# The product with v moved to the head of an attention slot

### What does this kernel compute?

```python
def band_attend(q, k, v, qpos, kpos, sinks):
    s = jnp.einsum('bnqkgd,bnskd->bnkgqs', q, k) * (HEAD_DIM ** -0.5)
    s = s - slopes * dist                       # ALiBi, one slope per head
    s = jnp.where(allowed, s, MASK_VALUE)       # own chunk of 64 and two chunks back
    m = jnp.maximum(jnp.max(s, axis=-1), sink)
    p = jnp.exp(s - m[..., None])
    denom = jnp.sum(p, axis=-1) + jnp.exp(sink - m)
    return jnp.einsum('bnkgqs,bnskd->bnqkgd', p / denom[..., None], v)

def attn_prompt(h, w_in, sinks, w_out):
    q, k, v, gate = qkv_gate(h, w_in)
    o = band_attend(...)                        # q, k, v cut into bands of the window
    return (o * jax.nn.silu(gate)) @ w_out, k[:, -WINDOW:], v[:, -WINDOW:]

x = x + gate[:, None] * y                       # both layers, then a final RMSNorm
```

### What does the change do?

In a slot the product of item c now stands first, in front of the bias of a new group ("BI", GpSimd) and the scores. The turns of item b stay behind the scores where the slot has scores, is no drained one and neither item is the sample's; elsewhere they are written down in front of "PH". As only TensorE acts on "S", "TR" and "PV", its order goes from scores, turns, product to product, scores, turns.

```diff
             first, second = [e for e in evacs if e[0] == "E1"], [e for e in evacs if e[0] == "E2"]
+            c, b = queue[0], queue[1]
             out = list(before)
+            out += [("PV", c)] if c is not None else []
             if a is not None:
                 if self.items[a]["tiles"][0] == 0 and (self.items[a]["g"], self.items[a]["hp"]) != (0, 0):
                     out.append(("BI", p, self.items[a]["g"], self.items[a]["hp"]))
                 out.append(("S", a))
-            c, b = queue[0], queue[1]
-            out += [("TR", b)] if b is not None else []
-            out += [("PV", c)] if c is not None else []
+            early = b is not None and a is not None and not drained and not self.items[a]["sample"] and not self.items[b]["sample"]
+            out += [("TR", b)] if early else []
             out += first + to_norm + second
             gate_out = [("OG", c)] if c is not None else []
             high = [("YH", c)] if c is not None else []
             low = [("PLO", b)] if b is not None else []
-            turn = [("PH", b)] if b is not None else []
+            turn = ([("PH", b)] if early else [("TR", b), ("PH", b)]) if b is not None else []
```

### What does the profiler show before the change?

The page is one execution under the profiler, slowest core; times in us unless marked ns, Lnnn a source line. Parts: engine busy times, 40 slices in busy tenths (PEclk is TensorE's granted clock), DMA queues, the critical chain, the costliest instruction groups (busy, mean ns, idle before and its releaser), DMA issues.

```text
span 1555.0 us, 26727 instructions
## 1 busy us (share of the span) xinstructions
PE 1512.8 (97%) x9517; PEld 1275.9 (82%) x9517; DVE 866.8 (56%) x2147; ACT 679.2 (44%) x1527; POOL 438.7 (28%) x410
## 2 busy tenths in 40 slices
PE   8999999999999999999999899999999999999997
PEld 6899997887778777788988897887788777878776
DVE  3556346564555555746666455665636665556652
ACT  5434433323332333235555544554535554455543
POOL 1333531212122221212322432333223333123332
PEclk9999999999999999999999999999999999999998
DMA  9878999997999799953333465334453344633323
GB/s 345 292 268 264 309 309 321 337 360 258 326 326 367 252 315 332 339 177 110 109 124 128 150 242 176 137 136 163 178 202 136 136 148 178 215 142 138 138 82 136
DMA packets 178305, 342.08 MB, mean 220 GB/s; under 512 B 32547, under 2 KB 95363, under 8 KB 177918
## 3 DMA queue, kind: packets, MB, share of 16 engines
q1 hardware_dynamic: 168958, 308.91, 57.1%
q10 hardware_dynamic: 9216, 31.46, 5.1%
HBM read 266.17 MB, written 74.35 MB: 219 GB/s over the span
## 4 chain that ended last, share of the span: by engine, by line
PE 81%; DVE 9%; issue 4%; ACT 3%; POOL 1%; DVEq 0%; ACTq 0%; POOLq 0%
PE ps_u L1081 65%; PE ps_s L1304 4%; PE ps_o L1348 3%; DVE work L1734 2%; PE ps_t L1325 2%; PE ps_o L1353 2%; PE ps_s L1081 1%; DVE ps_o L1763 1%; DVE pt_lo L1756 1%; DVE acc L1777 1%; DVE ps_u L1587 1%; DVE silu_g L1617 1%; ACT ps_u L1945 1%; ACT work L2051 1%; PE ps_t L1372 1%
## 5 line engine op out<-in xcount | busy, mean ns | idle before, releaser
L1081 PE MATMUL ps_u<-h_all_hi,w_hi 128*128 128x512 f32 (+2 forms) x1432 | 511.2, 357 | 2.8 <-DVE silu_g L1617 2.3
L1081 PE MATMUL ps_u<-h_all_lo,w_hi 128*128 128x512 f32 (+2 forms) x1432 | 505.5, 353 | 0.0
L1081 PE MATMUL ps_u<-h_all_hi,w_lo 128*128 128x512 f32 (+2 forms) x1432 | 505.5, 353 | 0.0
L1081 PEld LDWEIGHTS ps_u<-h_all_hi,w_hi 128*128 128x128 f32 x1432 | 270.3, 189 | 49.0 <-DVE silu_g L1617 6.5
L1081 PEld LDWEIGHTS ps_u<-h_all_hi,w_lo 128*128 128x128 f32 x1432 | 270.8, 189 | 37.1
L1081 PEld LDWEIGHTS ps_u<-h_all_lo,w_hi 128*128 128x128 f32 x1432 | 270.5, 189 | 34.9
L2194 POOL TENSOR_TENSOR work<-work,recip 128x512 f32<-128x512 f32 (+2 forms) x136 | 132.9, 997 | 310.7 <-DVE recip L1751 309.7
L1081 PE MATMUL ps_u<-y_hi,w_hi 128*128 128x512 f32 (+1 forms) x584 | 208.2, 356 | 0.8 <-POOL y_lo L2173 0.4
L1081 PE MATMUL ps_u<-y_hi,w_lo 128*128 128x512 f32 (+1 forms) x584 | 206.7, 354 | 0.0
L1081 PE MATMUL ps_u<-y_lo,w_hi 128*128 128x512 f32 (+1 forms) x584 | 206.3, 353 | 0.0
L2051 ACT ACTIVATE work<-work,neg_max 128x256 f32<-128x256 f32 (+1 forms) x272 | 132.0, 487 | 114.7 <-DVE sink_arg L1742 114.7
(11 more groups left out here) (278 smaller groups left out, 2224.5 us busy)
## 6 DMA issues: line engine op xcount, KB each, us to landing
w_hi<-w_hi_kept SPq DMA_DIRECT2D x176, 512.0 KB, 4.1
w_lo<-w_lo_kept SPq DMA_DIRECT2D x176, 512.0 KB, 5.3
chunks<-in_ada_w_dram SPq DMA_DIRECT2D x32, 512.0 KB, 6.4
w_hi_kept<-w_hi ACTq DMA_DIRECT2D x28, 512.0 KB, 3.9
w_lo_kept<-w_lo ACTq DMA_DIRECT2D x28, 512.0 KB, 5.6
w_hi_kept<-fore_hi SPq DMA_DIRECT2D x24, 512.0 KB, 7.0
w_lo_kept<-fore_raw SPq DMA_DIRECT2D x24, 512.0 KB, 8.2
opening<-in_ada_w_dram SPq DMA_DIRECT2D x16, 512.0 KB, 8.5
```

Of the source, the lines that this page charges most:

```text
L1081: last = nc.tensor.matmul(out, w, x, start=(i == 0), stop=(i == n - 1))
```

### How fast was the old version?

| | |
|---|---|
| time, median of 3 | 1556.78 us |
| profiled execution: its own time | 1556.83 us |
| profiled execution: span | 1555.0 us |
| TensorE busy | 1512.8 us, 97% |
| VectorE busy | 866.8 us, 56% |
| ScalarE busy | 679.2 us, 44% |
| GpSimd busy | 438.7 us, 28% |
| chain that ended last, by engine | PE 81%, DVE 9%, issue 4%, ACT 3% |

### What was predicted before the run?

The prediction took TensorE, busy 97% of the span, to bound the attention stages. Savings of 2.2 (kept keys) + 3.5 + 2.5 (drains) + 0.8 (maxima in part 0), about 9 us, gave 1548 us, range 1544 to 1555 us.

### Faster or slower?

The kernel now needs 0.51% less time.

The changed kernel takes 1549.75 us, the median of 4 runs (1547.65 to 1550.73), against 1557.24 us (1556.58 to 1557.71): 7.5 us less, ratio 0.9949, 95% interval 0.9937 to 0.9961. It is faster by about half a per cent. The profiled execution is the fastest of its four, 1547.65 us with a span of 1545.8 us and a mean granted clock of 0.996, where the other three, at 0.993 to 0.994, took 1549.07 to 1550.73 us; against the profiled one of before that is 9.2 us less in time and in span.

A forecast was written before the change was run, and what follows sets the result against it.

The forecast's parts named there:

- That TensorE bounds the stage and that only waits can be won: Attention stages: TensorE is busy 97% of the span, its matmuls stay 2.6 us per slot; gain only in remaining waits.
- That the maxima and the low half come earlier although the scores come later: Slots with all three: product ends about 1.4 us earlier, scores start 1.15 us later, row maxima and low half come earlier.
- The drains: Drains of parts 1 to 3: 3.5 us of turns' waits and most of 3.0 us at last products go.
- The kept keys: Waits on the kept keys behind the kv slot, 2.2 us in all, should vanish.
- That the changes between 64-row and 128-row matmuls stay as many and cost nothing more: Every attention slot: same matmuls, as many changes between 64-row and 128-row ones, so 2.6 us per slot stay.
- Some of the 2.6 us on the maxima in part 0 goes as well: Part 0: TensorE's waits on the row maxima, 2.6 us, shrink; counted as 0.8 us of gain.
- The strongest way to the other side: Around eight sample items waits grow 1 us each, some 60 slots cost 0.1 us more: about 1562 us; slower 0.06.

### Why was the prediction right, and where a step of it failed?

The main cause of the measured 7.5 us: the product's earlier end lets ScalarE and VectorE finish the slot's work sooner, and TensorE, the bound engine, no longer idles at 15 places in parts 1 to 3. With the product first in those parts alone the kernel took 1546.62 us against 1557.15 us; the drains alone brought 6.3 us (1550.81 us), the slots behind the key and value projections alone 4.8 us (1552.91 us against 1557.72 us). In the traces parts 1 to 3 took 607.42 us instead of 617.57 us, and those two groups of slots make up all of it (6.1 and 4.0 us). Part 0 gives some of it back: with the product first there alone the kernel took 1558.72 us against 1557.15 us (95% interval of the ratio 1.0 to 1.0019), and in the trace this is a fall of TensorE's clock.

- That TensorE bounds the stage and that only waits can be won: right. Its busy time is 1512.7 us after and 1512.8 us before; the span fell by 9.2 us, and the waits listed for it from 690 us on fell from 20 to 11 us.
- That the maxima and the low half come earlier although the scores come later, since VectorE is in order and still with the gate: right. In a slot that starts at the same time, within 0.1 us, in both traces the half copy, the first row maximum, the low half and the kept keys are all 1.49 or 1.50 us earlier, where 1.4 us was predicted.
- The drains, 3.5 + 2.5 = 6.0 us predicted: right, 6.1 us in the trace with the drains alone changed.
- The kept keys, 2.2 us predicted: the mechanism was right, the size was off. Changing only the slots that produce the keys took 3.96 us off parts 1 to 3, 0.44 us for each of nine waits listed at 0.24 us. A wait is counted from the end of the matmul before it, and those ends are modelled: a 512-column matmul is shown 0.39 to 0.40 us long, but in a full stream the next starts 0.23 us after it, so a wait behind a projection hides some 0.16 us more. In the slot with these waits the value transposes started 0.63 us behind the start of the last projection matmul before the change and 0.23 us after it, 0.40 us sooner. The Trainium skill says that the profiler computes a matmul's end and does not observe it (Perfetto Trace Analysis, section Tensor Engine Instruction (MATMUL, LD_WEIGHTS)); the 0.40 us agree.
- That the changes between 64-row and 128-row matmuls stay as many and cost nothing more: right, and it mattered. A slot with its projection takes 8.10 us after the change as before; with the product put between scores and turns it took 8.44 us, and that kernel, with nearly all waits of parts 1 to 3 gone, took 1556.79 us against 1557.15 us.
- "Some of the 2.6 us on the maxima in part 0 goes as well", a gain of 0.8 us: this step failed. Part 0 became 1.5 us longer (238.78 to 240.28 us). The two waits on the maxima did go, but around the sample's items the product now stands in front of scores that used to run ahead of TensorE's wait, and TensorE waits at the product instead: 0.8 to 1.8 us each at the prompt's products, 0.8 to 0.9 us at the sample's, 10.6 us in sum where there were 11.5 us. The 1.5 us themselves are a fall of TensorE's granted clock to half at 836 us: across it the projection matmuls come to stand 1.51 us later against the same ones of before, and over the rest of part 0 the shifts sum to less than 0.1 us. With the product first in part 0 alone the same was read, 1.51 us at a fall at 789 us. So the move won nothing there; that it brings the falls about is not shown, as they also stand in part 0 of kernels that keep the old order in it.
- The strongest way to the other side, eight waits around the sample's items longer by 1 us each and 0.1 us more for each of some 60 slots, 1562 us: neither came about. The waits of part 0 fell by 0.9 us in sum, and a slot kept its 8.10 us.

The two profiled executions differ by 9.2 us: 10.15 us from parts 1 to 3, less 1.5 us in part 0, and 0.5 us from ahead of part 0, where the order is the same. The medians differ by 7.5 us; where the 1.7 us between the two were lost no trace shows. The forecast of 1548 us came out 1.8 us low, and that it came so near is in part luck: it gave 1.9 us too little to parts 1 to 3 (8.2 of 10.1 us) and 2.3 us too much to part 0 (0.8 us won where 1.5 us were lost).

### What carries over to other kernels?

Where one engine is the bound and others work behind it in order, put first on it what releases the longest chain, and judge each place by what that operation itself waits for: in parts 1 to 3 no wait was left at the product and moving it up won 10.1 us; around the sample's items TensorE then waited at the product, up to 1.8 us at a time, and the same move won nothing. Keep operations of one array shape next to each other while reordering; an order that parted them cost 0.34 us a slot, 7.1 us of the 10.1 us, and with the waits that stayed nearly all the gain was gone. Before a difference of 1 or 2 us is put down to an edit, look at the granted clock of that stretch: here a single fall made up the whole 1.5 us. Short waits behind a stream of matmuls cost more than the list says, here 0.40 to 0.44 us where it showed 0.24 us.

### What did the runs show of the hardware?

In part 0 of the changed kernel the granted clock falls to 0.50, the 1.2 GHz level, from 836 to 838 us, right behind a stretch in which TensorE was busy for 1.08 of 2 us; the one wait in it is that of 0.92 us at the sample's product. Columns: stretch, length, busy us and instructions of PE, PEld, DVE, ACT and POOL, granted clock, DMA share and GB/s.

```profile
832.00:834.00 2.00, 1.08 (x9) 0.87 (x7) 1.42 (x4) 0.70 (x2) 0.20 (x1) 1.00 0.15 23
834.00:836.00 2.00, 2.00 (x20) 1.80 (x20) 1.42 (x7) 0.45 (x2) 1.56 (x4) 0.95 0.93 326
836.00:838.00 2.00, 2.00 (x11) 2.00 (x10) 1.13 (x8) 0.77 (x4) 0.02 (x1) 0.50 0.47 184
838.00:840.00 2.00, 2.00 (x13) 2.00 (x13) 0.34 (x2) 1.19 (x7) 0.32 (x1) 0.69 0.00 0
```

At 836 to 838 us TensorE ran 11 matmuls, where it ran 20 in the 2 us before. In the fall the projection matmuls of 272 columns start 0.23 us apart, against 0.13 us at full clock, and 15 of them make the 1.5 us.

Such a fall is not tied to one order of the slots. The kernel with part 0 alone changed shows one from 788 to 794 us, behind 0.92 busy of 2 us. Kernels with the old order in part 0 show theirs from 862 us on: the one with parts 1 to 3 alone changed behind 1.44 busy of 2 us, the one with the product first only in the value slots of these parts behind 0.68, the one with it first only in the slots behind the key and value projections behind 0.51, there up to 870 us. The kernel before was busy for 0.18 us from 860 to 862 us, and its clock stayed at 1.00. What a fall costs depends on where it comes: across a full projection it was 1.51 us, twice; at 862 us, among waits that the old order has there anyway, part 0 took 238.94 and 239.13 us against 238.78 and 238.47 us without a fall, and 240.59 us with the longer one. Whether the change in part 0 makes such falls more frequent stays open.
